# Attention outputs computed turned, with V stationary and two heads on two column halves

### Which function is being tuned?

```python
# kinds A and C                       # kind B
p = exp(scores - m)                   a = beta * prod(1 - beta)   # not divided by a sum
probs = p / (sum(p) [+ exp(sink-m)])  out = a @ v
out = probs @ v
...
h = layer_norm(ALPHA * h + concat(out_of_all_heads) @ w_out)
```

### What does the change do?

In `values`, V becomes the stationary operand: two heads' 64 columns lie side by side in the array, the transposed probabilities stream, and the outputs of a pair come out with the head's columns on partitions 0 to 63 and 64 to 127. Bank 7 is filled and read once for each pair: ScalarE rounds it into `xT_hi` (`o_hi`), VectorE puts the rest into `xT_lo` (`o_lo`). O is no longer transposed. The probabilities of kinds A and C are divided by their sums on VectorE before `second` transposes them (`first_end`), and the last pair's values stand behind the first chunk of `out0`. The staging buffer `m_stage` moves to the place of O, since `xT_hi` is now written during the stage, and GpSimd loads the layer-norm parameters once the last pair's bank is filled.

```diff
--- before.py
+++ after.py
@@ -176,7 +176,7 @@
 
         mem_tok = at("mem_tok", [P, TB, D], F32, o_mk)
         stage = at("stage", [P, 2, TB, W], F32, o_o)
-        m_stage = at("m_stage", [P, TB, W], F32, o_xt)
+        m_stage = at("m_stage", [P, TB, W], F32, o_o)
         gb = at("gb", [P, 2, D], F32, o_v)
         dist = at("dist", [P, TRI], F32, o_mask)
         b_add = at("b_add", [P, TRI], F32, o_mask + 4 * TRI)
@@ -520,31 +520,38 @@
                 def second(i, l=l, us=us):
                     b = T_BANK[i]
                     src = P_t[i % 2]
-                    pe.wait_ge(sem(f"probs_made{l}"), 2 * (i + 1))
+                    pe.wait_ge(sem(f"p_ready{l}"), i + 1)
                     d = claim(pe, f"{l}t{i}", b)
                     for q in range(3):
                         m = nc.tensor.transpose(d[:, q * P:(q + 1) * P], src[:, q * P:(q + 1) * P],
                                                 ident[:, :])
                     m.then_inc(filled[b], 1)
 
-                def values(i, l=l, us=us):
-                    vcol = us[i][4]
-                    wait_emptied(pe, f"{l}t{i}")
-                    if i == 0:
+                def values(p, l=l, us=us):
+
+                    pair_of = (2 * p, 2 * p + 1)
+                    for i in pair_of:
+                        wait_emptied(pe, f"{l}t{i}")
+                    if p == 0:
 
                         for name in names:
                             for t in range(TB if name not in TILES[l] else 0):
                                 wait_emptied(pe, f"{l}{name}.{t}")
-                    if i % 4 == 0:
-                        claim(pe, f"{l}o{i // 4}", 7, signal=False)
-                    pT = PT_t[i % 2]
-                    d = bank[7][:, :].rearrange("p (t u d) -> p t u d", t=TB, u=4)[:, :, i % 4, :]
-                    nc.tensor.matmul(d[:, 0, :], pT[:, 0:P], V[:, 0, vcol:vcol + DH], start=True,
-                                     stop=True, skip_group_check=True)
-                    nc.tensor.matmul(d[:, 1, :], pT[:, P:SEQ], V[:, 0, vcol:vcol + DH], start=True,
-                                     stop=False, skip_group_check=True)
-                    nc.tensor.matmul(d[:, 1, :], pT[:, SEQ:TRI], V[:, 1, vcol:vcol + DH], start=False,
-                                     stop=True, skip_group_check=True).then_inc(sem(f"unit_done{l}"), 1)
+                    d = claim(pe, f"{l}o{p}", 7)
+                    for kt in range(2):
+                        for i in pair_of:
+                            vcol, rows = us[i][4], slice(DH * (i % 2), DH * (i % 2) + DH)
+                            v = V[:, kt, vcol:vcol + DH]
+                            if kt == 0:
+                                nc.tensor.matmul(d[rows, 0:SEQ], v, PT_t[i % 2][:, 0:SEQ], start=True,
+                                                 stop=True, skip_group_check=True)
+                            else:
+                                m = nc.tensor.matmul(d[rows, P:SEQ], v, PT_t[i % 2][:, SEQ:TRI],
+                                                     start=False, stop=True, skip_group_check=True)
+                    m.then_inc(filled[7], 1)
+                    if p % 2:
+
+                        fillings[f"{l}oT.{p // 2}"] = fillings[f"{l}o{p}"]
 
                 fill_outs = {}
                 kv_pair = pair[0]
@@ -574,18 +581,16 @@
                         wait_emptied(pe, f"{name}.{t}")
                     transposes(f"{name}T", m_stage, 4, 2 * ((kv_pair + blk) % 2))
 
-                for p in range(NU // 2 + 2):
+                for p in range(NU // 2 + 1):
                     if p < NU // 2:
                         scores(p)
                     if p >= 2:
-                        values(2 * p - 3)
+                        values(p - 2)
                     for i in (2 * p, 2 * p + 1):
                         mem_kT(i)
                         mem_kv(i)
-                        if 2 <= i < NU + 2:
+                        if i >= 2:
                             second(i - 2)
-                    if 1 <= p <= NU // 2:
-                        values(2 * p - 2)
                 pair[0] = kv_pair + (1 if l == 0 else 2)
 
                 def normed_T(key, n):
@@ -603,9 +608,9 @@
                     chunk_product(blocks[name][0] + 1, outs, mT_hi, mT_lo, CK, False, True, W,
                                   done=chunk_used)
 
-                transposes(f"{l}oT", O, KT, 4, ready=[(sem(f"o_made{l}"), NU // 4)] * TB)
-                for i in range(2):
-                    product(f"{l}out{i}", xT_hi, xT_lo, ready=f"{l}oT", split_end=(i == 1))
+                product(f"{l}out0", xT_hi, xT_lo, ready=f"{l}oT",
+                        between=lambda c: values(NU // 2 - 1) if c == 0 else None)
+                product(f"{l}out1", xT_hi, xT_lo, split_end=True)
                 normed_T_beside(f"{l}n0", 3 * l, f"{l}kv3")
 
 
@@ -918,7 +923,7 @@
                 l, i = LNS[n]
 
                 if i == 0:
-                    pool.wait_ge(sem(f"unit_done{l}"), NU)
+                    wait_filled(pool, f"{l}o{NU // 2 - 1}")
                 else:
                     pool.wait_ge(sem("normed"), NORMED * n)
                 pool.dma_start(gb[:, 0, :], ln_g[l, i].partition_broadcast(P)).then_inc(sem("ln_in"), 16)
@@ -1159,7 +1164,7 @@
                     b = wait_filled(act, f"{l}t{i}")
                     if i >= 2:
 
-                        act.wait_ge(sem(f"unit_done{l}"), i - 1)
+                        wait_filled(act, f"{l}o{(i - 2) // 2}")
                     empties(copy(PT[:, 0:TRI], b[:, 0:TRI]), f"{l}t{i}")
 
                 def mem_evacuate(i, l=l):
@@ -1186,15 +1191,22 @@
 
                 act.wait_ge(sem("consts"), 1)
                 preload(ACT.Exp)
+                def o_hi(p, l=l):
+
+                    b = wait_filled(act, f"{l}o{p}")
+                    copy(xT_hi[:, p, :], b[:, 0:SEQ]).then_inc(sem("t_hi"), 1)
+
                 for i in range(NU + 2):
                     if i >= 2:
                         second(i - 2)
                     if i < NU:
                         first(i)
+                    if i % 2 and i >= 5:
+                        o_hi((i - 5) // 2)
                     mem_evacuate(i)
                     if i in KV_SPLIT[l]:
                         split(blocks[f"{l}kv0"][0] + KV_SPLIT[l][i])
-                split_to(f"{l}oT", xT_hi)
+                o_hi(NU // 2 - 1)
                 last_block(f"{l}out1")
                 start_rstd(3 * l)
                 split(last_chunk(f"{l}kv3"))
@@ -1571,9 +1583,21 @@
                                                 ALU.mult).then_inc(sem(f"max_made{l}"), 1)
 
                 def first_end(i, l=l, us=us):
+                    S, Pb = S_t[i % 2], P_t[i % 2]
                     if us[i][0] != "B":
+                        g, n = (i // 4) % 2, i % 4
+                        inv, total = row_inv[:, :, n], row_sum[:, g, :, n]
+                        dve.wait_ge(sem(f"probs_made{l}"), 2 * (i + 1))
+                        if us[i][0] == "A":
+                            dve.wait_ge(sem("sink_made"), i + 1)
+                            link(tt(inv, total, sink_exp[:, g, :, n], ALU.add))
+                            total = inv
+                        link(nc.vector.reciprocal(inv, total))
+                        nc.vector.tensor_scalar(Pb[:, 0:P], Pb[:, 0:P], row_inv[:, 0, n:n + 1], None,
+                                                ALU.mult)
+                        nc.vector.tensor_scalar(Pb[:, P:TRI], Pb[:, P:TRI], row_inv[:, 1, n:n + 1], None,
+                                                ALU.mult).then_inc(sem(f"p_ready{l}"), 1)
                         return
-                    S, Pb = S_t[i % 2], P_t[i % 2]
                     dve.wait_ge(sem("rest_made"), i - AH + 1)
 
                     for a, b in ((P, TRI), (0, P)):
@@ -1585,29 +1609,11 @@
                             link(ins)
                     link(ins)
                     tt(Pb[:, 0:TRI - 1], Pb[:, 0:TRI - 1], S[:, 1:TRI], ALU.mult)\
-                        .then_inc(sem(f"probs_made{l}"), 2)
-
-                def outputs(g, l=l, us=us):
-
-                    dve.wait_ge(sem(f"unit_done{l}"), 4 * g + 4)
-                    kind = us[4 * g][0]
-                    src = bank[7][:, :].rearrange("p (t u d) -> p t u d", t=TB, u=4)
-                    dst = O[:, :, g * 4 * DH:(g + 1) * 4 * DH].rearrange("p t (u d) -> p t u d", u=4)
-                    if kind == "B":
-                        ins = copy(dst, src)
-                    else:
-                        rs = row_sum[:, g % 2, :, :]
-                        if kind == "A":
-                            dve.wait_ge(sem("sink_made"), 4 * g + 4)
-                            link(tt(row_inv[:, :, :], rs, sink_exp[:, g % 2, :, :], ALU.add))
-                            link(nc.vector.reciprocal(row_inv[:, :, :], row_inv[:, :, :]))
-                        else:
-                            link(nc.vector.reciprocal(row_inv[:, :, :], rs))
```

(18 more changed lines are left out.)

### Where does the old version spend its time?

The page is one execution under the profiler, slowest core; times in us unless marked ns, Lnnn a source line. Parts: engine busy times, 40 slices in busy tenths (PEclk is TensorE's granted clock), DMA queues, the critical chain, the costliest instruction groups (busy, mean ns, idle before and its releaser), DMA issues.

```text
span 1689.4 us, 21502 instructions
## 1 busy us (share of the span) xinstructions
PE 1626.8 (96%) x7698; PEld 1344.8 (80%) x7698; DVE 1263.6 (75%) x1107; ACT 1035.0 (61%) x926; POOL 103.6 (6%) x121
## 2 busy tenths in 40 slices
PE   7999989999999998899999999999999999999996
PEld 6787768888787787688888888888888888888775
DVE  5576555555655574698898888889889888988996
ACT  4463535443435544377777777777777777777663
POOL 1002010000112210100000000000000000000110
PEclk9999999999999999899999999999999999999999
DMA  9525816556466453499999999999999999999992
GB/s 325 175 100 181 292 52 205 167 164 221 164 191 202 132 177 98 149 365 358 386 388 359 390 388 358 389 383 372 389 363 382 389 367 383 388 362 384 366 362 103
DMA packets 237815, 480.11 MB, mean 284 GB/s; under 512 B 8192, under 2 KB 11296, under 8 KB 237760
## 3 DMA queue, kind: packets, MB, share of 16 engines
q1 hardware_dynamic: 229456, 454.06, 75.2%
q0 software_dynamic: 6288, 21.63, 4.0%
q10 hardware_dynamic: 2016, 3.67, 0.6%
HBM read 473.54 MB, written 11.03 MB: 287 GB/s over the span
## 4 chain that ended last, share of the span: by engine, by line
PE 83%; DVE 7%; issue 6%; ACT 2%; DMA 1%; POOL 1%; DVEq 0%; ACTq 0%; POOLq 0%
PE bank L376 25%; PE bank L378 25%; PE bank L377 25%; PE bank L420 2%; PE bank L800 1%; DVE w_lo L1866 1%; DMA c_add<-gate_rows 1%; PE bank L652 1%; DVE w_lo L1380 1%; DVE X L1417 1%; DVE X L1426 1%; ACT w_hi L1030 1%; POOL c_add L878 1%; DVE stats L1406 0%; PE bank L631 0%
## 5 line engine op out<-in xcount | busy, mean ns | idle before, releaser
L1030 ACT ACTIVATE w_hi<-raw 128x2048 fp32r<-128x2048 f32 x321 | 608.7, 1901 | 262.8 <-PE bank L378 253.2
L1866 DVE TENSOR_TENSOR w_lo<-raw,w_hi 128x2048 fp32r<-128x2048 f32 x221 | 503.1, 2290 | 82.3 <-ACT w_hi L1030 78.5
L1380 DVE TENSOR_TENSOR w_lo<-raw,w_hi 128x2048 fp32r<-128x2048 f32 (+1 forms) x95 | 211.0, 2225 | 160.3 <-ACT w_hi L1030 159.7
L376 PE MATMUL bank<-w_hi,xe_hi 128*128 128x512 f32 x736 | 293.0, 398 | 1.5 <-DVE w_lo L1866 1.5
L378 PE MATMUL bank<-w_hi,xe_lo 128*128 128x512 f32 x736 | 288.0, 391 | 0.0
L377 PE MATMUL bank<-w_lo,xe_hi 128*128 128x512 f32 x736 | 287.3, 390 | 0.0
L376 PE MATMUL bank<-w_hi,xT_hi 128*128 128x512 f32 (+1 forms) x560 | 216.6, 387 | 8.3 <-DVE w_lo L1380 5.4
L377 PE MATMUL bank<-w_lo,xT_hi 128*128 128x512 f32 (+1 forms) x560 | 214.2, 383 | 0.0
L378 PE MATMUL bank<-w_hi,xT_lo 128*128 128x512 f32 (+1 forms) x560 | 214.1, 382 | 0.0
L378 PEld LDWEIGHTS bank<-w_hi,xe_lo 128*128 128x128 f32 x736 | 138.5, 188 | 29.9
L376 PEld LDWEIGHTS bank<-w_hi,xe_hi 128*128 128x128 f32 x736 | 138.6, 188 | 29.1 <-DVE w_lo L1866 1.9
(11 more groups left out here) (282 smaller groups left out, 2183.9 us busy)
## 6 DMA issues: line engine op xcount, KB each, us to landing
raw<-in_moe_w_gate_dram SPq DMA_DIRECT2D x96, 1024.0 KB, 8.8
raw<-in_moe_w_up_dram SPq DMA_DIRECT2D x96, 1024.0 KB, 8.3
raw<-in_moe_w_down_dram SPq DMA_DIRECT2D x96, 1024.0 KB, 7.3
raw<-in_mem_wkv_dram SPq DMA_DIRECT2D x16, 1024.0 KB, 5.0
raw_more<-in_moe_w_up_dram SPq DMA_DIRECT2D x16, 1024.0 KB, 8.6
raw_more<-in_moe_w_gate_dram SPq DMA_DIRECT2D x16, 1024.0 KB, 8.7
raw_more<-in_moe_w_down_dram SPq DMA_DIRECT2D x16, 1024.0 KB, 7.7
raw<-in_c_w_in_dram SPq DMA_DIRECT2D x12, 1024.0 KB, 5.1
```

What stands on the lines that cost most here:

```text
L376: nc.tensor.matmul(d, xh, hi[:, k, :], start=(first and k == 0), stop=False)
L1030: return nc.scalar.activation(dst, src, ACT.Copy)
L1380: tt(w_lo[s][:, 0:n], raw[c % NRAW][:, 0:n], w_hi[s][:, 0:n].bitcast(F32), ALU.subtract).then_inc(lo_made, 1)
L1866: tt(w_lo[s][:, :], raw_exp[r][:, :], w_hi[s][:, :].bitcast(F32), ALU.subtract).then_inc(lo_made, 1)
```

### How fast was the old version?

| | |
|---|---|
| median of 3 runs | 1689.61 us (1689.59 to 1690.06) |
| profiled execution | 1691.19 us, span 1689.4 us |
| TensorE busy | 1626.8 us, 96% of the span |
| VectorE busy | 1263.6 us, 75% |
| ScalarE busy | 1035.0 us, 61% |
| chain that ended last | TensorE 83%, VectorE 7%, issue 6%, ScalarE 2% |
| attention stage of layer 0 | about 71 to 140 us |
| attention stage of layer 1 | about 512 to 586 us |

### What was expected?

The prediction took TensorE to bound both attention stages and summed 1689.6 - 20 (work removed) + 25 (waits for bank 7) + 6 (clock) to about 1700 us. Its range was 1684 to 1716 us, with slower at 0.69.

### What happened to the run time?

The kernel now needs 0.53% more time.

The changed kernel took 1699.56 us (median of 4 runs, 1698.91 to 1704.96) against 1689.84 us before: a ratio of 1.0053, 95% interval 1.0039 to 1.0068. It is slower by about 9.7 us, and the forecast was 1700. The profiled execution took 1698.91 us.

The account below looks back on a forecast made before the run.

Parts of the forecast that it names:

- The wait for bank 7: Attention stages: a pair's values wait until ScalarE and VectorE read the previous output; about 2 us, six times a layer, plus 25 us.
- The gain: Attention stages: a pair's values take 0.8 us, not 1.42, giving 9 us; unturned O gives 5.5 us per layer; minus 20 us.
- TensorE bounds both attention stages: Both attention stages: TensorE runs memory projections between score, value and transpose instructions, in layer 1 without a gap.
- The division mostly hides: Attention stages: the division added on VectorE mostly hides; no time was added for it in the sum.
- The clock term, plus 6: Attention stages: standing costs TensorE clock; if some of the twelve bank 7 waits bring this, plus 6 us more.
- The way to the other side: Attention stages: output reads come before scores end, bank wait below 1 us, no clock lost; near 1681 us; faster given 0.18.

### Why the total was right, and which steps were not

The forecast was 1700 us, as minus 20 for TensorE's time taken out of the two attention stages, plus 25 for a new wait, plus 6 for clock, with the division on VectorE mostly hidden. The kernel took 1699.56 us. In its trace the first two terms are nearly as long as forecast (19.8 and 21.9 us), and the other two steps missed.

As time, no term came out as forecast. Taken by the length of the two stages, with the division left out and the reads of bank 7 early they took 6.4 us less than before the change, and not 20. The late reads then cost 9.5 us, and 11.5 beside the division, and not 25. The division cost 4.0 us, and 6.0 beside the late reads, and not nothing. Together the stages grew by 9.1 us. So the direction and its main cause were foreseen, but that the total came out within 1 us is luck: a gain and a cost that were both too large, a clock term that wasn't there and a cost left out cancelled.

**The wait for bank 7: right, and the main cause; as time too large.** The forecast was that each pair's values would wait until ScalarE and then VectorE had read the pair before out of the one bank, about 2 us, six times a layer, 25 us. The trace shows twelve waits, 21.9 us, mean 1.83. With the two reads moved one head earlier, and nothing else changed, the waits fell to 1.0 us and the kernel took 1688.45 us, 0.28% less than before the change where the change had cost 0.53%. With the reads left late and the values moved behind other TensorE work the waits fell to 5.2 us and the time to 1689.05 us, 0.15% less than before the change. Between two kernels that both leave the division out, the early reads took off 14.1 us of the whole time. The loss of 9.7 us is thus mainly due to the place of these reads in the engines' programs, not to the turned product.

**The gain: right in its parts, and a third of it in time.** The forecast was 0.8 us for the values of two heads where they took 1.42, and 5.5 us at each end of a layer from O no longer being turned. The trace shows 0.80 us, and 5.6 and 5.5 us net. Over seven pairs and two layers the values give 8.7 us, together 19.8. Two heads do run beside each other on the two column halves: four records of 256 columns pass in 0.45 us (107.80 to 108.25), where four of a product that fills the whole array take 0.87. The Trainium skill says so ("TensorEngine Tiling (Array Packing)", Key Properties: different tiles execute in parallel), and the trace agrees. The same section says that a change of tiling mode drains TensorE. Here the last row of the output product ahead of the turned values starts 0.31 us before them (147.75 to 148.06), against 0.23 us from row to row within the product, so the change into the mode costs 0.1 us or less; what the change back costs isn't told apart in the trace.

What failed is the step that TensorE bounds both attention stages, so that all the time it is spared comes back. With the division left out and the reads early, layer 1's stage took 73.35 us instead of 79.80, but layer 0's 90.57 instead of 90.51: there TensorE was busy for 4.0 us less and stood for 4.0 us more, mostly for the stick-breaking product (3.2 us) and at one row of the memory projection (2.7 us).

**"The division mostly hides": wrong.** VectorE divides the probabilities of 24 heads before the transposes. With the division left out the two attention stages took 173.4 us instead of 179.4, 6.0 less, 3.7 of it standing of TensorE and 2.3 its busy time for the same matmuls; with the reads of bank 7 already early, leaving it out gave 4.0 us. With two more multiplications for each head, 14.4 us of VectorE time, the kernel took 1712.96 us and the stages grew by 11.6 us: 7.2 us more standing of TensorE, and 4.5 us more of its busy time at a lower clock. VectorE was busy for only 117.5 of 179.4 us, and still had little room: it works in order, the division waits there for ScalarE's exponentials, and the next scores' banks are emptied only behind it. In the changed kernel scores and transposes waited 5.3 us for VectorE's reads of the score banks, where the kernel before had one such wait of 0.4; without the division they waited 2.3 us, with the two more multiplications 9.0.

**The clock term, plus 6: too large.** It was read from one wait of 2.1 us, around which the granted clock averaged 0.72. After the change, of twelve waits three were followed by a stretch at half rate: those of 2.2, 2.4 and 4.3 us. Behind the wait of 2.21 us it was 3.2 us long, which is 1.6 us lost. Through 30 us with shorter waits the clock stayed at 1.00. One more stretch at half rate, 3.4 us long, stood near the start of layer 0, behind two waits for the score banks of 1.25 and 1.12 us. The kernel before had its own half-rate stretches at the ends of both layers, and the clock over the stages was 0.96 in either kernel. On balance there was no such loss.

**The way to the other side: right in kind, wrong in size.** It was put that with the bank wait below 1 us and no clock lost the kernel would end near 1681 us, 8.6 less than before. With the reads early the waits were 1.0 us in all and the time was 1688.45, 4.3 less than the kernel before took beside it. Of 20.9 us of waits removed, 11.5 came back in the stages. The rest showed up as waits for the next things in line: the stick-breaking product on VectorE (3.2 us, 0.8 in the changed kernel), the copy of the transposes on ScalarE (2.3 us in one wait), and the row of the memory projection (2.7 us). Without the division as well the stages took 163.9 us, 6.4 less than the 170.3 before the change, and not 20 less. TensorE's part of that is clear (150.5 us busy instead of 161.8); which of the waits that are left could still be removed was not tried.

### What carries over to other kernels?

When a change makes a buffer be handed over more often, look up where its readers stand in their own programs. A reader that is free may still come late because its in-order program puts other work, here a copy and two activations, ahead of the read. The length of a wait in the trace is not what its removal returns: here about half came back (11.5 of 20.9 us), since the next waits in line took much of the rest. Nor need time taken off the busiest engine come back: in layer 0 TensorE was busy for 4.0 us less, and the stage was no shorter. An engine that is busy for two thirds of a stage can still have little room, if its added work stands in the chain from scores to probabilities.

### What did the runs show of the hardware that was not expected?

The clock did not follow the sum of idle time. In the changed kernel, over 30 us of layer 1 in which TensorE stood for 6.7 us in pieces of at most 1.4 us, the granted clock was 1.00; behind a wait of 2.21 us a stretch ran at half rate, with 0.42 us from one 512-column matmul to the next instead of 0.23. But in layer 0 a stretch at half rate also came behind two waits of only 1.25 and 1.12 us close to each other. With the waits lengthened by a second multiplication on VectorE the clock over layer 1's stage fell from 0.96 to 0.89.
